# Routing stage of a mixture-of-experts trunk: chosen experts and places ahead, row multiplications beside the counts, token weights behind the third low part

### Which function is being tuned?

```python
h = rmsnorm(x, g_ffn[l])
logits = (t @ w_router).astype(jnp.float32) + b_router
top_val, top_idx = lax.top_k(logits, TOP_K)              # 2 of 8 experts per token
probs = jax.nn.softmax(top_val, axis=-1)
weights = jnp.sum(jax.nn.one_hot(top_idx, N_EXPERTS) * probs[..., None], axis=1)
out = jnp.zeros_like(t)
for e in range(N_EXPERTS):                               # D_FF_EXPERT = 3584
    out = out + weights[:, e:e+1] * swiglu(t, w_gate[e], w_up[e], w_down[e])
```

### Which lines change?

The order of VectorE's operations in the routing stage is another. The multiplications of `hn` by the gain move from ahead of the logits to behind `chosen`, where TensorE counts. `chosen` is made straight after the indices of the largest two. The token weights (wait for the exponential, reciprocal, `w_exp`) and expert 0's `w_col` become `routing_weights()`, which comes behind the third low part, `low(0, 2)`. `low(0, 0)` and the test for a crowded expert move behind the first `pick`. TensorE gets one wait, for `dve_weights`, ahead of its loop over the experts.

```diff
-                    dve.wait_ge(g["ffn_gain_in"], 16)
-                    dve.wait_ge(S_["pe_tr"], 4 * PER["pe_tr"])
-                    for a in range(TT):
-                        step(dve.tensor_tensor(hn[:, a], hn[:, a], gain_rows, ALU.mult), g["dve_gained"])
-
                     dve.wait_ge(g["pe_router"], 1)
                     step(dve.tensor_scalar(logits_T, bank[4][0:NE, 0:T], b_router[:], None, ALU.add), g["router_read"])
...
                     step(dve.tensor_copy(top_f[:], top_at[:]))
-                    r_ = [rt[:, :, k:k + 1] for k in range(4)]
-                    step(dve.tensor_tensor(r_[0], top[:, :, 1:2], top[:, :, 0:1], ALU.subtract), g["router_read"])
-                    dve.wait_ge(g["act_top"], 1)
-                    step(dve.tensor_scalar(r_[2], r_[1], 1.0, None, ALU.add))
-                    step(dve.reciprocal(r_[2], r_[2]))
-                    step(dve.tensor_tensor(r_[3], r_[1], r_[2], ALU.mult))
-                    step(dve.memset(w_exp[:], 0.0))
-                    step(dve.memset(place[:], -1.0))
-                    for a in range(TT):
-                        step(dve.tensor_scalar(w_exp[:, a, 0:NE], e_iota[:], top_f[:, a, 0:1], rt[:, a, 2:3],
-                                               ALU.is_equal, ALU.mult))
-                        step(dve.tensor_scalar(w_tmp[:, a], e_iota[:], top_f[:, a, 1:2], rt[:, a, 3:4],
-                                               ALU.is_equal, ALU.mult))
-                    step(dve.tensor_tensor(w_exp[:, :, 0:NE], w_exp[:, :, 0:NE], w_tmp[:], ALU.add))
-
                     for a in range(TT):
                         step(dve.tensor_scalar(chosen[:, a], e_iota[:], top_f[:, a, 0:1], None, ALU.is_equal))
                         step(dve.scalar_tensor_tensor(chosen[:, a], e_iota[:], top_f[:, a, 1:2], chosen[:, a],
                                                       ALU.is_equal, ALU.add),
                              g["dve_route"] if a else g["dve_order"])
-                    low(0, 0)
+                    r_ = [rt[:, :, k:k + 1] for k in range(4)]
+                    step(dve.tensor_tensor(r_[0], top[:, :, 1:2], top[:, :, 0:1], ALU.subtract), g["router_read"])
+                    step(dve.memset(place[:], -1.0))
+                    dve.wait_ge(g["ffn_gain_in"], 16)
+                    dve.wait_ge(S_["pe_tr"], 4 * PER["pe_tr"])
+                    for a in range(TT):
+                        step(dve.tensor_tensor(hn[:, a], hn[:, a], gain_rows, ALU.mult), g["dve_gained"])
                     dve.wait_ge(g["pe_route"], 3)
...
                     step(dve.tensor_scalar(place[:, :, 0:NE], place[:, :, 0:NE], 1.0, None, ALU.subtract))
-
-                    step(dve.reduce_max(most[:], bank[5][:, 0:NE], AX_X))
-                    step(dve.tensor_scalar(crowded[:], most[:], P + 0.5, None, ALU.is_gt), g["dve_route"])
                     dve.wait_ge(g["pool_route"], 2)
+
+                    def routing_weights():
+                        dve.wait_ge(g["act_top"], 1)
...
+                        step(dve.tensor_tensor(w_exp[:, :, 0:NE], w_exp[:, :, 0:NE], w_tmp[:], ALU.add))
+                        step(dve.tensor_copy(w_col[:].rearrange("p (a o) -> p a o", o=1), w_exp[:, :, 0:1]), g["dve_weights"])
...
-                    build_pick(0)
+                    for a in range(TT):
+                        dve.tensor_scalar(pick[:, a], slot_iota, place[:, a, 0:1], None,
+                                          ALU.is_equal).then_inc(g["dve_pick" if a else "dve_order"], 1)
+                    counts[id(g["dve_order"])] += 1
+                    step(dve.reduce_max(most[:], bank[5][:, 0:NE], AX_X))
+                    step(dve.tensor_scalar(crowded[:], most[:], P + 0.5, None, ALU.is_gt), g["dve_route"])
+                    low(0, 0)
                     low(0, 1)
                     for n in range(2):
                         picked_low(0, n)
                     low(0, 2)
+                    routing_weights()
                     expert(0, 0, first_units, 0)
...
                     gather(0)
                     expert(0, first_units, 0)
+                    pe.wait_ge(g["dve_weights"], 1)
                     with pe.Fori(0, NE - 1) as e:
```

More of the change, by code:

```diff
@@ L227, in hybrid_trunk @@
         rows_in = [ctx.enter_context(nc.semaphore(f"rows_in{l}")) for l in range(DEPTH)]
-        g = sems("x_in x_in_1 dve_turn states_in mats_in side_in gain_in final_in out_done "
+        g = sems("dve_weights x_in x_in_1 dve_turn states_in mats_in side_in gain_in final_in out_done "
                  "trunk_hi trunk_lo trunk_used pe_params act_params "
@@ L1298, in _ @@
                     step(dve.tensor_scalar(place[:, :, 0:NE], place[:, :, 0:NE], 1.0, None, ALU.subtract))
-                    step(dve.reduce_max(most[:], bank[5][:, 0:NE], AX_X))
-                    step(dve.tensor_scalar(crowded[:], most[:], P + 0.5, None, ALU.is_gt), g["dve_route"])
                     dve.wait_ge(g["pool_route"], 2)
+                    def routing_weights():
+                        dve.wait_ge(g["act_top"], 1)
+                        step(dve.tensor_scalar(r_[2], r_[1], 1.0, None, ALU.add))
+                        step(dve.reciprocal(r_[2], r_[2]))
+                        step(dve.tensor_tensor(r_[3], r_[1], r_[2], ALU.mult))
+                        step(dve.memset(w_exp[:], 0.0))
+                        for a in range(TT):
+                            step(dve.tensor_scalar(w_exp[:, a, 0:NE], e_iota[:], top_f[:, a, 0:1], rt[:, a, 2:3],
+                                                   ALU.is_equal, ALU.mult))
+                            step(dve.tensor_scalar(w_tmp[:, a], e_iota[:], top_f[:, a, 1:2], rt[:, a, 3:4],
+                                                   ALU.is_equal, ALU.mult))
+                        step(dve.tensor_tensor(w_exp[:, :, 0:NE], w_exp[:, :, 0:NE], w_tmp[:], ALU.add))
+                        step(dve.tensor_copy(w_col[:].rearrange("p (a o) -> p a o", o=1), w_exp[:, :, 0:1]), g["dve_weights"])
                     def build_pick(e):
```

### Where does the old version spend its time?

The page is one execution under the profiler, slowest core; times in us unless marked ns, Lnnn a source line. Parts: engine busy times, 40 slices in busy tenths (PEclk is TensorE's granted clock), DMA queues, the critical chain, the costliest instruction groups (busy, mean ns, idle before and its releaser), DMA issues.

```text
span 1691.7 us, 23412 instructions
## 1 busy us (share of the span) xinstructions
PE 1632.2 (96%) x8800; PEld 1414.0 (84%) x8800; DVE 1325.8 (78%) x1167; ACT 1064.6 (63%) x1011; POOL 198.0 (12%) x246
## 2 busy tenths in 40 slices
PE   6999999999999997999999999999999999999997
PEld 6888979999899895888888888888888888888885
DVE  5888476454688946788988988988988988988986
ACT  7555353434665634577777767767767767767775
POOL 5855063000005400000000000000000000000000
PEclk9999999999999999899999999999999999999998
DMA  7433445555543245899999999999999999999992
GB/s 205 137 125 113 144 157 175 181 193 180 167 153 121 92 165 200 305 372 336 358 362 339 363 365 336 361 356 347 354 361 344 358 348 356 365 342 359 360 366 106
DMA packets 236959, 453.73 MB, mean 268 GB/s; under 512 B 13034, under 2 KB 87050, under 8 KB 236890
## 3 DMA queue, kind: packets, MB, share of 16 engines
q1 hardware_dynamic: 235953, 451.54, 75.0%
q0 software_dynamic: 736, 1.21, 0.3%
q10 hardware_dynamic: 201, 0.05, 0.0%
HBM read 451.72 MB, written 1.05 MB: 268 GB/s over the span
## 4 chain that ended last, share of the span: by engine, by line
PE 83%; DVE 8%; issue 4%; POOL 3%; ACT 2%; DMA 0%; ACTq 0%; DVEq 0%; POOLq 0%
PE bank L1429 24%; PE bank L1431 24%; PE bank L1430 24%; PE bank L1425 8%; DVE conv_acc L1127 1%; PE bank L1707 1%; DVE unit_lo L1256 1%; DVE arena L1094 1%; DVE raw_lo L957 1%; ACT unit_hi L869 1%; DVE hT_lo L1000 1%; PE bank L1486 1%; DVE picked_lo L1314 1%; PE bank L1725 0%; PE bank L1726 0%
## 5 line engine op out<-in xcount | busy, mean ns | idle before, releaser
L1256 DVE TENSOR_TENSOR unit_lo<-arena,unit_hi 128x2048 fp32r<-128x2048 f32 x336 | 764.2, 2289 | 126.7 <-ACT unit_hi L869 125.7
L869 ACT ACTIVATE unit_hi<-arena 128x2048 fp32r<-128x2048 f32 x336 | 643.9, 1920 | 214.0 <-PE bank L1431 214.0
L1429 PE MATMUL bank<-unit_hi,picked_hi 128*128 128x512 f32 x896 | 354.4, 396 | 1.7 <-DVE unit_lo L1256 1.6
L1431 PE MATMUL bank<-unit_hi,picked_lo 128*128 128x512 f32 x896 | 349.6, 390 | 0.0
L1430 PE MATMUL bank<-unit_lo,picked_hi 128*128 128x512 f32 x896 | 348.9, 389 | 0.0
L957 DVE TENSOR_TENSOR raw_lo<-arena,raw_hi 128x2048 fp32r<-128x2048 f32 x75 | 180.8, 2414 | 89.1 <-ACT raw_hi L619 88.4
L1429 PE MATMUL bank<-hT_hi,raw_hi 128*128 128x256 f32 x832 | 240.2, 289 | 4.6 <-DVE hT_lo L1000 4.0
L1430 PE MATMUL bank<-hT_lo,raw_hi 128*128 128x256 f32 x832 | 236.2, 284 | 0.0
L1431 PE MATMUL bank<-hT_hi,raw_lo 128*128 128x256 f32 x832 | 236.0, 284 | 0.0
L1429 PEld LDWEIGHTS bank<-unit_hi,picked_hi 128*128 128x128 f32 x896 | 168.2, 188 | 38.2 <-DVE unit_lo L1256 4.6
L1431 PEld LDWEIGHTS bank<-unit_hi,picked_lo 128*128 128x128 f32 x896 | 168.2, 188 | 35.9
(11 more groups left out here) (322 smaller groups left out, 1882.1 us busy)
## 6 DMA issues: line engine op xcount, KB each, us to landing
arena<-in_moe_w_gate SPq DMA_DIRECT2D x112, 1024.0 KB, 6.7
arena<-in_moe_w_up SPq DMA_DIRECT2D x112, 1024.0 KB, 7.0
arena<-in_moe_w_down SPq DMA_DIRECT2D x112, 1024.0 KB, 6.6
arena<-in_w_in SPq DMA_DIRECT2D x42, 1024.0 KB, 5.0
arena<-in_ffn_w_gate SPq DMA_DIRECT2D x11, 1024.0 KB, 5.2
arena<-in_ffn_w_up SPq DMA_DIRECT2D x11, 1024.0 KB, 5.1
arena<-in_ffn_w_down SPq DMA_DIRECT2D x11, 1024.0 KB, 5.0
arena<-in_w_o SPq DMA_DIRECT2D x8, 1024.0 KB, 5.0
```

Of the source, the lines that this page charges most:

```text
L869: act.activation(unit_hi[:, q], unit_raw[:, r], ACT.Copy).then_inc(g["split_hi"], 1)
L1256: dve.tensor_tensor(unit_lo[:, q], unit_raw[:, r], unit_hi[:, q].bitcast(F32), ALU.subtract).then_inc(g["split_lo"], 1)
L1429: pe.matmul(o, lhs_hi, rhs_hi, start=first, stop=False)
L1431: return pe.matmul(o, lhs_lo, rhs_hi, start=False, stop=last)
```

### How long did it take before?

| | kernel before |
|---|---|
| median time | 1694.12 us |
| the profiled execution's own time | 1693.49 us |
| its span in the profile | 1691.7 us |
| PE busy | 1632.2 us (96%) |
| DVE busy | 1325.8 us (78%) |
| ACT busy | 1064.6 us (63%) |
| chain that ended last | PE 83%; DVE 8%; issue 4%; POOL 3%; ACT 2% |
| mean granted TensorE clock, whole span | 0.989 of full |
| granted clock, 671 to 672 us | 1.00 |
| granted clock, 672 to 674 us | 0.62 |
| granted clock, 674 to 684 us, in each stretch | 0.50 |
| granted clock, 686 to 687 us | 0.93 |
| granted clock, 687 to 692 us, in each stretch | 1.00 |

### Did it help?

Run time stayed within half a per cent, down by 0.29%.

| | before | changed |
|---|---|---|
| median time, 8 runs each | 1694.05 us | 1689.71 us |
| lowest to highest | 1693.08 to 1696.42 us | 1684.99 to 1691.97 us |
| the profiled execution's own time | 1693.49 us | 1691.97 us |
| its span | 1691.7 us | 1690.2 us |
| PE busy | 1632.2 us | 1635.8 us |

The ratio is 0.9971, 95% interval 0.9960 to 0.9982: 4.34 us less by the medians.

A forecast was written before the change was run, and what follows sets the result against it. The bound was TensorE waiting for VectorE's serial order between router and first expert unit. A gain of 4.7 us, less 0.2 and 0.3 for the clock's return, made 4.2 us: 1689.9 us, 1688.4 to 1691.3 in 8 of 10.

The forecast's parts named there:

- The logits can be read 1.9 us earlier: Routing stage, VectorE: without two row multiplications ahead, the logits' read begins near 668.95 instead of 670.83, 1.9 us earlier.
- Postponing the weights takes another 2.8 us off the way to the chosen experts: Routing stage, ahead of `chosen`: the exponential's wait and the token weights leave the way, about 2.8 us.
- The row multiplications fill the counts' time: VectorE beside TensorE's counts: difference, memset and 2.5 us of row multiplications fill until 675.2, about 0.4 us longer than before.
- The gather starts 4.7 us earlier: End of routing, TensorE: the gather starts near 676.4 instead of 681.08, 4.7 us earlier.
- VectorE has the first picked low part ready just in time: VectorE behind the pick: two low parts of 2.29 us, then the first picked low part finished near 682.0.
- The clock falls again, and its return costs 0.3 us: TensorE's gather: the clock falls again as TensorE still idles; gather ends near 682.7 to 683.4; 0.3 us entered.
- The weights behind the third low part cost up to 0.3 us, entered as 0.2: Fourth expert unit: VectorE's fourth low part ends near 691.1, TensorE wants it at 690.9; at most 0.3 us.
- The rival of a clock that comes back late: First expert units: three run at half clock, 8.2 us lost less 4.2 gained, 1698.1 us; slower by over 0.2% had 0.03.
- The rival of a clock that stays high: Gather: up to 2.5 us shorter, VectorE's low parts bind at 682.0, gain 5.3 us, 1688.8 us; no separate chance given.

### Why was the prediction right?

The forecast was 1689.9 us, faster; 1689.71 us was measured, 0.2 us below it and 4.34 us below the kernel before. The ratio's interval leaves a gain of 3.0 to 6.8 us, so that the time came this close to the forecast is partly luck; what bears the forecast out is the stage's own times in the traces.

The main cause of the outcome: between the router's multiplications and the gather, TensorE waited for VectorE's program order, and the change took 4.76 us of work off that order. From the start of the router's last multiplication to the start of the gather the kernel before took 12.51 us and the changed one 7.75; to the first expert multiplication 18.50 and 14.17 us. From there to the end both took 1004.6 us, so the whole time shrank by the same 4.3 us. The stretch times below come from one trace of each kernel. Step by step:

- *The logits can be read 1.9 us earlier once the row multiplications no longer stand ahead of them.* Measured 1.87 us (2.26 and 0.39 us behind the start of the router's last multiplication).
- *Postponing the weights takes another 2.8 us off the way to the chosen experts.* The counts start 8.59 us behind the router's last multiplication before and 3.81 after, 4.78 us earlier; 4.7 was forecast. The weights' part of it is 4.78 - 1.87 = 2.91 us. With this part of the change alone (weights, chosen experts and crowded test in the new order, rows and first low part where they were) the kernel took 1690.46 us against 1693.82, and the way to the first expert multiplication 15.22 us: 3.28 of the 4.33 us.
- *The row multiplications fill the counts' time.* Right, and it depended on a detail that the change brought with it: the first low part had filled that time and had to leave. With the rows moved alone the kernel took 1694.14 us against 1693.82, no gain (ratio 1.0003, 0.9993 to 1.0013), and the gather started 0.48 us later than before. With the weights postponed in all of them, four kernels differ only in these two moves. Neither rows nor low part moved: the way to the first expert multiplication is 15.22 us. Only the low part moved behind the pick: 15.16 us, 1691.04 us against 1693.82, and VectorE idled 2.15 us beside the counts. Only the rows moved beside the counts: 15.43 us, 1691.26 us against 1693.26. Both moved, the change: 14.17 us. So the rows' move is worth 0.99 us with the low part's move and nothing without it. The intervals of the four times overlap, so this rests on the traces; the gather's start, ahead of the clock's return, orders the four in the same way (9.31, 9.22, 9.94 and 7.75 us behind the router's last multiplication).
- *The gather starts 4.7 us earlier.* Measured 4.76. The two smaller terms in it also came out: the rows fill the counts' time 0.48 us longer than the low part did (0.4 forecast), and the crowded test and `w_col` took 0.46 us off the way behind it (0.5 forecast).
- *VectorE has the first picked low part ready just in time.* It was ready 1.09 us ahead of the first expert multiplication, so this bound cost nothing.
- *The clock falls again, and its return costs 0.3 us.* The granted clock was at 0.50, the lower of the two levels (1.2 GHz of 1.2 and 2.4), from the counts to near the gather's end in both kernels, as forecast; in both TensorE had idled ahead of the counts, 5.51 and 2.60 us, and with that time filled by multiplications it stayed at 1.00. From its start to the first expert multiplication the gather took 6.42 us instead of 5.99, so 0.43 us went back. In the traces of the kernel before, the changed one and the four variants without filling, this piece lay between 5.47 and 6.42 us with the same 16 multiplications (32 rows in the trace). The clock's return explains the spread: it came 5.06 us behind the gather's start in the kernel before, 5.96 in the changed one, and 3.98, 3.99, 4.89 and 4.94 in the variants whose piece took 5.47, 5.49, 5.91 and 5.94 us. Each piece less half the time until the return is 3.44 to 3.49 us. Why the return came later in one trace than in another is not shown; the 0.3 us entered was a guess of the right size. The Trainium skill, "TensorE: Matmul & The Clock Gate", section "What's actually happening", says that how many slow multiplications a kernel runs before the clock rises varies from run to run of the same kernel; the spread of 2.0 us in the return between these traces agrees in kind, though they are different kernels with one trace each.
- *The weights behind the third low part cost up to 0.3 us, entered as 0.2.* This is the term that was mis-sized: the fourth unit was indeed late, by 0.26 us, but the kernel before had lost 0.20 us at the fifth, and that pause is gone. From the first expert multiplication to VectorE's first product of gate and up it was 13.18 us before and 13.16 us after. The net is zero.

So the terms are 4.76 - 0.43 = 4.33 us where the forecast had 4.7 - 0.2 - 0.3 = 4.2. The two small misses, 0.13 too little for the clock and 0.2 too much for the weights, partly cancel, and that is luck.

The rival of a clock that comes back late, with three expert units at half speed, did not occur in any trace: in the changed kernel the clock was back 0.46 us ahead of the first expert multiplication, in the others 0.9 to 1.5 us.

The rival of a clock that stays high was priced at 5.3 us of gain with VectorE's low parts as the new bound. With filling multiplications on TensorE the granted clock did stay at 1.00, the gather took 3.74 us instead of 6.66, and the first picked low part ended 0.11 us ahead of the first expert multiplication, so that bound exists. The kernel took 1688.26 us against 1693.82, and the way to the first expert multiplication 13.58 us, 4.92 us less than in the kernel before. The filling delayed the counts by 1.9 us but VectorE's places by only 0.39 us; without these 0.39 us the gain would be 5.3 us, an estimate from these rows and the rival's own price.

### What carries over to other kernels?

When one engine's serial order holds up another, write down the way from landmark to landmark and ask of each operation whether anything on the way reads it; what is read much later (here the token weights, needed only by the first combination) can go behind the work that feeds the busy engine. A gap in which one engine waits for another is worth its length once: before moving work into it, look at what fills it now, and move that too, or the move gains nothing. A gain of a quarter of a per cent is best read from a stage's own landmarks, because the stages ahead of it can differ by as much between two executions.

### What did the runs show of the hardware?

The profiled execution of the changed kernel reached the routing 2.89 us later than that of the kernel before, with the same work ahead of it. Windows of the kernel before and then of the changed one (stretch, length, busy of PE, PEld, DVE, ACT, POOL, granted clock, DMA share, GB/s) differ in the granted clock:

```profile
0.00:40.00 40.00, 23.67 (x171) 23.31 (x172) 24.85 (x56) 28.65 (x49) 22.22 (x65) 0.96 0.74 204
40.00:80.00 40.00, 36.23 (x281) 35.38 (x281) 29.74 (x46) 26.67 (x34) 35.89 (x60) 0.96 0.49 158
80.00:120.00 40.00, 37.96 (x249) 35.47 (x248) 32.83 (x51) 22.71 (x48) 23.88 (x16) 1.00 0.35 111
```

```profile
0.00:40.00 40.00, 24.15 (x161) 23.57 (x162) 25.24 (x56) 28.00 (x47) 22.28 (x64) 1.00 0.74 204
40.00:80.00 40.00, 37.31 (x284) 36.39 (x284) 29.18 (x45) 27.25 (x35) 35.81 (x61) 0.93 0.49 158
80.00:120.00 40.00, 37.96 (x237) 35.37 (x236) 29.58 (x50) 21.24 (x44) 21.06 (x14) 0.94 0.33 106
```

The low stretches lie elsewhere in each execution, and the whole delay arises among them: the VectorE operation below starts at 97.26 us in the kernel before and at 100.19 us in the changed one, and from there to the routing the distance stays at 2.9 us.

```profile
97.26 0.69 DVE L1070 TENSOR_TENSOR arena<-bank,arena 128x512 f32<-128x512 f32 x1 [3.51 <-PE bank L1486]
```

```profile
100.19 0.69 DVE L1070 TENSOR_TENSOR arena<-bank,arena 128x512 f32<-128x512 f32 x1 [3.77 <-PE bank L1490]
```

That fits a clock that falls at slightly different moments, but no run here isolates it. Whether it also explains the 7 us between the changed kernel's fastest and slowest run stays open.

VectorE's small operations cost far more than their size suggests: a 128x2 multiplication takes 164 ns, an 8-element comparison with one per-partition operand 231 ns, with two 290 ns, and a subtraction of 2048 elements, a thousand times the 128x2 one, 2289 ns. The Trainium skill, "VectorE: DVE Perf Modes", section "The TRN2 errata — SBUF-src ops pay a fixed extra latency per instruction", gives 2291 ns for a float32 operation of two tensors with 2048 elements and says that each instruction pays a fixed cost that does not shrink with the operand; this trace agrees with both. So the chain of eleven small operations from the difference to the end of the weights, with the wait for the exponential, was worth 2.91 us on the way to the counts, and the two row multiplications, with 128x1024 elements each, 1.87 us.
